# Projections and attention in one block, with the output projection split in two

## The edit

The bodies of the first two blocks become functions, and each engine runs both, one after the other, in one block. All tiles of the two stages are laid out by hand in shared rooms (`layouts`, left out here), and they share the 8 PSUM banks. The panels are taken in another order: the values of heads 4 to 7 come after the output gate; the output projection is cut into a half that reads the mLSTM heads (8 panels of 4 tiles), which runs at the start of the attention stage, and a half that reads the attention heads, which stays in the last block; the embedding projection is packed in two panels of 8 tiles and runs in and behind the last two turns. Pairs 0 and 1 are both loaded during the projections. The exponential is written in place. GpSimd adds the first half to the residual, the result of the embedding projection is kept in SBUF. Lines are shown without their common indentation.

```diff
-    for first in (0, A_Q, A_K, A_V, 3 * M_WIDTH):
+    values = [panel(w_in, 0, KD, A_V + j * P) for j in range(M_HEADS)]
+    for first in (0, A_Q, A_K):
         out += [panel(w_in, 0, KD, first + j * P) for j in range(M_HEADS)]
-    out += [panel(w_out, 0, KD, j * P) for j in range(KD)]
+    out += values[0:2] + [panel(w_in, 0, KD, 3 * M_WIDTH + j * P) for j in range(M_HEADS)] + values[2:4]
+    out += [panel(w_out, 0, M_HEADS, j * P) for j in range(KD)]
+    for g in range(KD // EMBEDS):
+        columns = w_proj[:, g * EMBEDS * P:(g + 1) * EMBEDS * P]
+        out.append(([columns[:, e * P:(e + 1) * P].rearrange("(k p) n -> p k n", p=P) for e in range(EMBEDS)], KD))
+    out += [panel(w_out, M_WIDTH, KD - M_HEADS, j * P) for j in range(KD)]
...
-    for j in range(KD):
-        out += [panel(w_gate, 0, KD, j * P), panel(w_proj, 0, KP, j * P)]
+    out += [panel(w_gate, 0, KD, j * P) for j in range(KD)]
...
 SyncE, projections
             if m == N_O + 1:
                 sp.wait_ge(normed, H)
                 sp.wait_ge(stage_stored[0], (STAGED.index(N_V) // 2 + 1) * 16)
                 pairs.load(sp, 0)
+                sp.wait_ge(stage_stored[1], (STAGED.index(N_V + 1) // 2 + 1) * 16)
+                pairs.load(sp, 1)
...
 TensorE, attention
+        def first_half(j):
+            n, f = OUT + j, FIRST_FILL[OUT] + j
+            pe.wait_ge(ring.split, n + 1)
+            pe.wait_ge(emptied, f - FILLS + 1)
+            pe.wait_ge(mix_split, M_HEADS)
+            three_products(nc, banks[:, f % FILLS, 0:Q], ring.w_hi(n), ring.w_lo(n), lambda k: mixm_hi[:, k, :], lambda k: mixm_lo[:, k, :],
+                           M_HEADS).then_inc(ring.filled, 1)
+        def embed(j):
+            n, e = EMB + j // EMBEDS, j % EMBEDS
...
+            three_products(nc, banks[:, 4 + j % 4, 0:OWN], lambda k: ring.w_hi(n)(e * KP + k), lambda k: ring.w_lo(n)(e * KP + k),
+                           lambda k: p_hi[:, k, :], lambda k: p_lo[:, k, :], KP).then_inc(ring.filled, 1)
...
         score(0)
         score(1)
+        for j in range(KD):
+            first_half(j)
+            if j == 2:
                 turn_values(0, 0)
+            if j == 5:
+                turn_values(0, 1)
         for n in range(ALL):
...
+            if n >= ALL - 2:
+                embed(2 * (n - ALL + 2))
+                embed(2 * (n - ALL + 2) + 1)
         weigh(ALL - 1)
+        embed(4)
+        embed(5)
         turn_heads(PAIRS - 1)
+        embed(6)
+        embed(7)
...
 ScalarE, attention
+        for j in range(KD):
+            ring.round_up(act, OUT + j + AHEAD)
+            if j == 1:
+                exps(0)
+            if j == 2:
+                pairs.round_queries(act, 1)
+                pairs.round_keys(act, 1, 0)
+            if j == 4:
+                exps(1)
+                pairs.round_keys(act, 1, 1)
...
+        keep_embedding(0)
+        keep_embedding(1)
         first_bank(ALL - 1)
...
 VectorE, attention
+        def first_half_out(j):
+            dve.wait_ge(ring.filled, FIRST_FILL[OUT] + j + 1)
+            nc.vector.tensor_copy(part[:, j, :], banks[:, (FIRST_FILL[OUT] + j) % FILLS, 0:Q]).then_inc(emptied, 1)
...
 GpSimd, attention
+        nc.gpsimd.tensor_tensor(h1[:], h1[:], part[:], ALU.add).then_inc(part_added, 1)
...
 rest_of_block, TensorE
             for j in range(KD):
-                product(OUT + j, begin(j)[:, 0:Q], lambda k: mix_hi[:, k, :], lambda k: mix_lo[:, k, :], KD)
+                product(OUT_LATE + j, begin(j)[:, 0:Q], lambda k: mix_hi[:, k, :], lambda k: mix_lo[:, k, :], KD - M_HEADS)
...
-                product(PLE + 2 * j + 1, begin(GATES + 2 * j + 1)[:, 0:OWN], lambda k: p_hi[:, k, :], lambda k: p_lo[:, k, :], KP)
```

More of the change, by code:

```diff
@@ L7 @@
+import math
 import numpy as np
@@ L126, in __init__ @@
         self.first = None
+        self.landed, pieces = [], [0] * RAW
+        for n, (rows, _) in enumerate(panels):
+            pieces[n % RAW] += len(rows) if isinstance(rows, list) else 1
+            self.landed.append(16 * pieces[n % RAW])
         self.loaded = [pools.sem(f"loaded{s}") for s in range(RAW)]
         self.upper, self.split, self.filled = pools.sems("upper split filled")
-        self.after = [fill_at(n, len(fills_of(n)) - 1) + 1 if n < OUT else FIRST_FILL[OUT] + n + 1 - OUT for n in range(len(panels))]
+        self.after = FIRST_FILL[1:]
     def slot(self, part, n):
@@ new lines, in place, with of_head, sync, load_x @@
+    def place(n, i):
+        return FIRST_FILL[n] + i - FIRST_FILL[N_K]
+    def of_head(r, step):
+        h, odd = divmod(r - 2 - step, 2)
+        return h if not odd and 0 <= h < H else None
+    SPREADS = {1: (0, 1, 2), 2: (3, 4, 5), 3: (6, 7)}
+    ROW_BANKS = (pC, pG, pX)
+    def sync(sp):
+        def load_x(b, k):
+            if b:
+                sp.wait_ge(x_split, (b - 1) * KD + k + 1)
+                sp.wait_ge(squared, (b - 1) * KD + k + 1)
+            sp.dma_start(x_in[:, k], xT[k * P:(k + 1) * P, b * BANK:(b + 1) * BANK]).then_inc(x_loaded[k], 16)
+        def load_w(k, first):
+            if first > M_WIDTH:
+                sp.wait_ge(wk_split, k + 1)
+            sp.dma_start(w_raw[:, k], w_in[k * P:(k + 1) * P, first:first + BANK]).then_inc(w_loaded[k], 16)
+        sp.dma_start(consts.all[:], columns).then_inc(constants_loaded, 16)
+        for k in range(KD):
+            load_x(0, k)
+            load_w(k, M_WIDTH)
+        for k in range(KD):
+            load_w(k, 2 * M_WIDTH)
+        for b in range(1, BLOCKS):
+            for k in range(KD):
+                load_x(b, k)
+        sp.wait_ge(wv_split, KD)
+        for n in range(RAW):
+            ring.load(sp, n)
+        for n in range(RAW, OUT_LATE + RAW):
+            ring.load(sp, n)
+            m = n - RAW - AHEAD - 1
+            if m in STAGED:
+                store(sp, m)
+            if m == N_O + 1:
+                sp.wait_ge(normed, H)
+                sp.wait_ge(stage_stored[0], (STAGED.index(N_V) // 2 + 1) * 16)
+                pairs.load(sp, 0)
+                sp.wait_ge(stage_stored[1], (STAGED.index(N_V + 1) // 2 + 1) * 16)
+                pairs.load(sp, 1)
+        for s in range(2):
+            sp.wait_ge(stage_stored[s], len(STAGED) // 2 * 16)
@@ new lines, in state, with fill @@
+                tiles = tiles_of(b)
+                for c in range(tiles):
+                    last = nc.tensor.matmul(state_bank(h), k_tok[:, h, c], v_tok[:, c, h], start=c == 0, stop=c == tiles - 1)
+                last.then_inc(stated, 1)
+        def fill(n, i):
+            f = fill_at(n, i)
+            b, first, width = fills_of(n)[i]
+            if i == 0:
+                pe.wait_ge(ring.split, n + 1)
+            if f >= FILLS:
+                pe.wait_ge(emptied, f - FILLS + 1)
+            elif f < 2:
+                pe.wait_ge(k_emptied, K_FILLS)
+            else:
+                pe.wait_ge(v_emptied, V_FILLS)
+            three_products(nc, pF[:, f % FILLS, 0:width], ring.w_hi(n), ring.w_lo(n),
+                           lambda k: x_hi[b][:, k, first:first + width], lambda k: x_lo[:, b, k, first:first + width],
+                           KD).then_inc(ring.filled, 1)
@@ new lines, in turn_rows @@
+        def turn_rows():
+            pe.wait_ge(exponent_done, BLOCKS)
+            pe.wait_ge(rstd_done, BLOCKS)
+            pe.wait_ge(v_emptied, V_FILLS)
+            for t in range(TILES):
+                nc.tensor.transpose(pG[0:H, t * P:(t + 1) * P], lf[:, 1 + t], ident[:])
+            nc.tensor.transpose(pG[0:H, TILES * P:(TILES + 1) * P], m_col[:, BLOCKS % 2], ident[:])
+            for t in range(TILES):
+                last = nc.tensor.transpose(pX[0:H, t * P:(t + 1) * P], gates[:, 1 + t, H:2 * H], ident[:])
+            last.then_inc(rows_turned, 1)
@@ new lines, in turn_own, with spread_row @@
+        def turn_own():
+            pe.wait_ge(own_ready, 1)
+            for i in range(TILES):
+                last = nc.tensor.transpose(pX[:, i * H:(i + 1) * H], u_own[:, i * P:(i + 1) * P], ident[0:H, 0:H])
+            last.then_inc(cols_turned, 1)
+        def spread_row(j):
+            if j == 0:
+                pe.wait_ge(masks_made, 3 + TILES + H)
+                pe.wait_ge(c_done, BLOCKS * H)
+                pe.wait_ge(cols_done, 1)
+            if j >= 3:
+                pe.wait_ge(spread_out, j - 2)
+            nc.tensor.matmul(ROW_BANKS[j % 3][:, 0:Q], one_head[:, j // 2], own_row[:, j % 2, :], start=True, stop=True).then_inc(spread, 1)
@@ new lines, in tensor @@
+        spread_roots(0)
+        for b in range(BLOCKS):
+            if b:
+                keys(b, 0)
+                sum_ahead(b - 1)
+                keys(b, 1)
+                turn_max(b - 1)
+                keys(b, 2)
+                spread_max(b - 1)
+                keys(b, 3)
+            for s in range(2 * TOK):
+                values(b, s)
+                if b and s == 0:
+                    state(b - 1)
+                if s in TURN_AFTER:
```

(169 more changed lines are left out.)

2225 lines of the change are left out of this document (1015 added, 1210 removed).

## What the kernel has to compute

```python
a = rmsnorm(h, g_mix[i])
z = a @ w_in[i]
...
mh = mlstm_chunkwise(mq, mk, mv, mi, mf)
mh = (head_layernorm(mh, g_mhead[i], M_HEADS) * jax.nn.sigmoid(mo.astype(jnp.float32))).astype(x.dtype)
...
ah = chunk_band_attention(aq, ak, av, rel_bias[i])
h = h + jnp.concatenate([mh, ah], axis=-1) @ w_out[i]
h = h + conv_glu_ffn(rmsnorm(h, g_ffn[i]), w_ffn_up[i], w_ffn_conv[i], b_ffn_conv[i], w_ffn_down[i])
gate = jax.nn.sigmoid((rmsnorm(h, g_ple[i]) @ w_ple_gate[i]).astype(jnp.float32)).astype(x.dtype)
h = h + (p[i] @ w_ple_proj[i]) * gate
return rmsnorm(h, g_final)
```

## Baseline

| | before |
|---|---|
| median of 3 runs | 740.57 us (740.53 to 744.0) |
| profiled execution | 740.73 us, span 739.0 us |
| PE busy | 680.2 us (92%) |
| DVE, ACT, POOL busy | 368.9, 360.7, 340.7 us |
| granted TensorE clock, cores 0 to 3 | 0.957 to 0.971 |
| granted TensorE clock, cores 4 to 7 | 0.923 to 0.929 |
| core spans | 722.0 to 739.0 us |

### Its profile

One profiled execution on the slowest core, in us unless ns is written; L12 is line 12 of the kernel. 1 busy time (PEld: TensorE's weight loads), 2 busy tenths in 40 slices (PEclk: granted clock), 3 DMA queues, 4 the chain that ended last, 5 costly groups with the idle time before them and its releaser, 6 DMA issues. The chain is left out here.

```text
span 739.0 us, 11933 instructions; the slowest of 8 cores (722.0 to 739.0 us)
## 1 busy us (share of the span) xinstructions
PE 680.2 (92%) x4652; PEld 632.8 (86%) x4652; DVE 368.9 (50%) x743; ACT 360.7 (49%) x633; POOL 340.7 (46%) x197
## 2 busy tenths in 40 slices
PE   5877999999999869999995899999999999999995
PEld 4667888888889758888895797999999999999995
DVE  5466374374343471577515466455555555232274
ACT  6365537537416532323124565457566665545462
POOL 3444105005004345433221451568777777798772
PEclk9978999999999979999999899888888888999997
DMA  8703103400002244232088930664756666576451
GB/s 239 229 1 86 29 1 101 130 1 1 0 1 66 78 122 108 59 96 75 24 252 225 244 118 1 189 169 114 195 155 166 170 171 157 147 206 185 136 144 57
DMA packets 122992, 85.88 MB, mean 116 GB/s; under 512 B 3252, under 2 KB 113716, under 8 KB 122420
## 3 DMA queue, kind: packets, MB, share of 16 engines
q1 hardware_dynamic: 122936, 85.11, 42.4%
HBM read 80.12 MB, written 4.98 MB: 115 GB/s over the span
## 5 line engine op out<-in xcount | busy, mean ns | idle before, releaser
L155 POOL TENSOR_TENSOR w_lo<-w_raw,w_hi 128x1024 fp32r<-128x1024 f32 (+1 forms) x108 | 241.1, 2244 | 172.7 <-ACT w_hi L149 172.3
L149 ACT ACTIVATE w_hi<-w_raw 128x1024 fp32r<-128x1024 f32 (+1 forms) x108 | 106.4, 987 | 76.3 <-PE inp_pF L78 48.7
L76 PE MATMUL rest_pF<-rest_x_hi,w_hi 128*128 128x258 f32 (+1 forms) x416 | 125.9, 303 | 2.8 <-POOL w_lo L155 2.0
L78 PE MATMUL rest_pF<-rest_x_hi,w_lo 128*128 128x258 f32 (+1 forms) x416 | 124.9, 300 | 0.0
L77 PE MATMUL rest_pF<-rest_x_lo,w_hi 128*128 128x258 f32 (+1 forms) x416 | 124.8, 300 | 0.0
L1148 POOL TENSOR_TENSOR all_mixed<-all_mixed 128x512 f32<-128x512 f32 x28 | 39.6, 1413 | 114.8 <-ACT all_mixed L615 114.8
L76 PEld LDWEIGHTS rest_pF<-rest_x_hi,w_hi 128*128 128x128 f32 x416 | 88.9, 214 | 3.6 <-issue 2.7
L77 PEld LDWEIGHTS rest_pF<-rest_x_lo,w_hi 128*128 128x128 f32 x416 | 89.0, 214 | 0.1
L78 PEld LDWEIGHTS rest_pF<-rest_x_hi,w_lo 128*128 128x128 f32 x416 | 89.0, 214 | 0.0
L78 PE MATMUL inp_pF<-w_hi,inp_x_lo 128*128 128x260 f32 x256 | 74.6, 292 | 0.0
L77 PE MATMUL inp_pF<-inp_x_lo,w_hi 128*128 128x258 f32 (+2 forms) x192 | 63.8, 332 | 0.0
(11 more groups left out here) (300 smaller groups left out, 1725.6 us busy)
## 6 DMA issues: line engine op xcount, KB each, us to landing
w_raw<-w_ffn_up SPq DMA_DIRECT2D x44, 512.0 KB, 4.5
w_raw<-w_in SPq DMA_DIRECT2D x20, 512.0 KB, 4.6
all_early<-xT SPq DMA_DIRECT2D x32, 256.0 KB, 4.1
w_raw<-w_ffn_down SPq DMA_DIRECT2D x16, 512.0 KB, 5.0
w_raw<-w_in SPq DMA_DIRECT2D x16, 256.0 KB, 7.1
w_raw<-w_out SPq DMA_DIRECT2D x8, 512.0 KB, 7.4
w_raw<-w_ple_gate SPq DMA_DIRECT2D x8, 512.0 KB, 4.3
zA<-inp_stage SPq DMA_DIRECT2D x8, 416.0 KB, 5.2
```

Of the source, the lines that this page charges most:

```text
L76: nc.tensor.matmul(out, w_hi(k), x_hi(k), start=start and k == 0, stop=False)
L78: last = nc.tensor.matmul(out, w_lo(k), x_hi(k), start=False, stop=stop and k == kt - 1)
L149: self.nc.scalar.activation(self.slot(0, n)[:, 0:kt, :], self.raw[:, n % RAW, 0:kt, :], ACT.Copy).then_inc(self.upper, 1)
L155: self.nc.gpsimd.tensor_tensor(self.slot(1, n)[:, 0:kt, :], self.raw[:, n % RAW, 0:kt, :], f32(self.slot(0, n)[:, 0:kt, :]), ALU.subtract) ...
```

## Measured

New time over old: 1.0117, so slower.

| | before | after |
|---|---|---|
| median | 741.47 us (731.24 to 744.0) | 745.61 us (742.7 to 756.8) |
| runs behind it | 11 | 11 |
| ratio, 95% interval | | 1.0117 (1.0068 to 1.0166) |

What follows compares the result with a forecast made beforehand. TensorE was taken to bound the kernel up to the attention, with waits around and inside it. Waits 10.3, slow stretches 4.5 and tail 3, against 3 of costs, net about 15 us: 740.6 to 725.6; predicted 725.5 us, range 718 to 732.

Steps and rivals of the forecast that it cites:

- The 2.5 us at the barrier, the 5.4 us for data and the 2.4 us for an exponential go: 10.3 us: Around and inside the attention: TensorE's waits at the block change, for pair 1's data and for an exponential go, 10.3 us.
- 4.5 us come back from stretches at half clock: After the two long waits around the attention: TensorE's slow stretches give back 4.5 us, an estimate.
- The tail gives 3 us and the shorter panels cost 3 us: Tail's work moved into the last turns gives about 3 us; shorter output panels and GpSimd's extra addition cost 3 us (estimate).
- The halves of the output projection keep TensorE's work the same: Output projection: cutting it into two halves leaves TensorE's work unchanged, as does moving the embedding projection.
- The strongest other way: Loads of two pairs and weight panels land late, ScalarE stands in first half: 745 us; slower by over 0.5%: 0.03.
- Its second part: In the strongest other way, half panels run at VectorE's and ScalarE's pace, 2 us each where TensorE needs 1.5.
- TensorE is busy in every stretch of 10 us before 390 us: Up to the attention: the kernel is bound by TensorE, busy in every 10 us stretch before 390 us.

## Afterwards

### Why the prediction was wrong

The prediction was 725.5 us, 15 us faster; it was 745.6 us, slower by 1.2%.

**The main cause of the outcome is that the new order asks for more ahead of the first pair's turns than the DMA engines bring in time, and that each engine takes its work in a fixed order, so that one piece not yet there stops it.** Among what is asked for early are two embedding panels and two output panels, rounded by ScalarE ahead of the first pair's turns, though TensorE needs them only in and behind the last turns, tens of us later. The DMA engines are near saturation at that time: on core 2, in five of the six stretches of 10 us from 380 to 440 us their busy share is 0.88 to 1.04, at 215 to 288 GB/s. After the change TensorE stood twice: 5.9 us, while ScalarE stood 10.61 us for a panel of the first half queued behind the loads of the second pair of heads (pair 1), and 7.1 us, while VectorE stood 9.45 us for the halo's bias (which the first pair's fifth turn adds) and the embedding input, issued behind those late panels. After it had stood, its granted clock was at half for a while (a mean of 0.75 from 400 to 410 us, 0.71 from 430 to 440 us).

What shows it are the variants. With the halo's bias issued five panels earlier, VectorE's stop went. With the values and bias of the second pair issued four panels later, TensorE's 5.9 us became 0.3. With both, and the other late loads moved forward too, both stops went, and TensorE waited 12.6 us for ScalarE, which now stood 11.29 us in front of an embedding panel's rounding. Four such variants, which only changed which load comes first, took 742.4 to 744.6 us. With those roundings put into the last two turns of the second and third pairs, the embedding input rounded one pair later and the last two panels loaded behind the fourth pair, all on top of the reordered loads, the kernel took 730.3 us (0.9999 of the kernel before, where the same order without it had 1.0136), TensorE's waits from 385 to 440 us on core 2 fell to 1.3 us, and the attention stage was 75.0 us where the change had 92.0. TensorE's work and the DMA engines' were the same. Which of these three parts gives how much, and whether they would do without the reordered loads, was not run.

Point by point:

- *The 2.5 us at the barrier, the 5.4 us for data and the 2.4 us for an exponential go: 10.3 us.* This step failed. The barrier's 2.5 us did go, and the attention started 4.1 us sooner. The wait for data didn't go but moved and grew: 5.9 us in the first half of the output projection, where ScalarE stood 10.61 us for a panel, and 7.1 us in the first pair's turns, where VectorE stood 9.45 us for the halo's bias and the embedding input. All waits from 385 to 440 us rose from 9.4 to 14.2 us on core 2. The 2.4 us for an exponential were a wait of three cores (3.2, 0.7 and 2.4 us on cores 1, 3 and 4) and not of the other five, so it was no term of every core's path. The prediction took the earlier load of pair 1 as enough, though the 94% DMA share and 281 GB/s of the stretch that it cited showed a transfer limit: a load issued earlier there pushes another one back. Nor did it count what else the new block asks for early, two embedding panels, two of the late output panels, the embedding input and the residual.
- *4.5 us come back from stretches at half clock.* This failed with it. The clock did fall after TensorE had stood, as was argued, but with two stops there were 17.0 us at half from 400 to 440 us where there had been 10.2, which costs at most 3.4 us instead of giving 4.5. When the stops were taken away, the clock was 1.00 over the whole attention stage.
- *The tail gives 3 us and the shorter panels cost 3 us.* The second was too small: it measured 8.0 us. Everything behind the output projection should have been shorter by the embedding matmuls moved out of it (about 50; 86 such matmuls fill 10 us, so 5.8 us) and was 2.2 us longer, 8.0 us lost. TensorE's waits explain most of that: in this stage of core 2 they were 5.9 us before and 11.9 after, 6.0 us more, and the wait for the low part of the normed input alone rose from 0.7 to 8.1 us. The clock fell with it, to 0.70 from 500 to 510 us and 0.83 from 700 to 710 us, where it had been 1.00. The last half-projection takes 1.7 us a panel where a full one took 3.2, so VectorE's 2.3 to 2.6 us for one operation beside GpSimd no longer hides. That cause is read from the traces only. Putting the additions of squares behind the low parts didn't shorten the wait and made the kernel 8 us slower, since ScalarE then stood 11.6 us for the norm and could round no weights. Of the 3 us expected from the tail, the change of block behind the attention kept its wait (1.7 us before, 1.9 after); only the stretch at half clock around it (0.52 from 460 to 470 us before) went.
- *The halves of the output projection keep TensorE's work the same.* Right: the second half is 97 matmuls in the trace where the whole was 192, and took 13.8 us, with 12.0 us of TensorE's time, where the whole one took 25.3.
- *The strongest other way: the loads don't land in time, ScalarE stands in the first half, 745 us.* This is what happened, to 0.6 us of the time. Slower had been given a chance of 0.03. It named one place, and the larger stop was one it didn't name, the turns of the first pair. Its second part, half panels at 2 us each, didn't happen: the second half's eight panels ran at 13.8 / 8 = 1.7 us. So the mechanism was named and the closeness of the time is in part luck.
- *TensorE is busy in every stretch of 10 us before 390 us.* It is not: on the same core it was busy for 5.3 us from 260 to 270 us and 6.0 us from 30 to 40 us. No term of the sum rests on it.

In-order work decided three times in this case, each time at the first thing in an engine's program that wasn't ready: the 4.9 us of ScalarE in the kernel before, the 10.6 us after, and the 11.6 us for the norm in the variant with the moved sums.

What stays open is why the repaired variant is only as fast as the kernel before. In the profiles its core 2 is 7.3 us shorter (720.2 against 727.5 us): 3.9 us by the earlier start of the attention, 4.9 us in attention and output projection (88.7 against 93.6 us), less 1.5 us in all that follows. But each profile is a single execution. Over the runs on the repaired variant's chip the median core of a run took 723.7 us, where the kernel before took 724.7 (medians of 10 and 13 runs), and the medians of the whole time are equal at 730.3 and 730.2 us. So of the 7.3 us about 1 us is left for a typical core, and nothing for the slowest.

### What to carry to other kernels

When work is moved ahead, write down for each in-order engine what it must have received before it may do the next critical thing, and put the preparation of data needed late behind the critical work of that engine. Where the DMA engines are already busy nearly all the time, as here at a share of 0.88 to 1.04, an earlier load isn't free: it moves another one back, and the sum of waits is what has to be predicted, not the one wait that was removed. When four reorderings of loads give nearly the same time and the stop only moves, look for what they share, and test that.

### What the runs showed of the hardware

VectorE takes five times as long for one operation beside GpSimd at the start of the feed-forward. The timeline of core 2 after the change, with the same form of operation three times, and GpSimd's under it:

```profile
499.41 0.47 DVE L1940 SCALAR_TENSOR_TENSOR rest_x_lo<-att_h,all_consts,rest_x_hi 128x258 fp32r<-128x258 f32 x1
...
500.48 2.27 DVE L1940 SCALAR_TENSOR_TENSOR rest_x_lo<-att_h,all_consts,rest_x_hi 128x258 fp32r<-128x258 f32 x1
...
505.17 2.56 DVE L1940 SCALAR_TENSOR_TENSOR rest_x_lo<-att_h,all_consts,rest_x_hi 128x258 fp32r<-128x258 f32 x1
```

```profile
499.90 7.54 POOL L164 TENSOR_TENSOR w_lo<-w_raw,w_hi 128x1024 fp32r<-128x1024 f32 x3 [1.03 <-ACT w_hi L158]
```

It takes 0.47 us before GpSimd's three subtractions begin and 2.27 and 2.56 us beside them, which is about the length of one subtraction, 7.54 / 3 = 2.5 us. The Trainium skill, "SBUF — State Buffer", section "Who interferes with whom", has an instruction of VectorE with two SBUF inputs contend with a GpSimd instruction that reads SBUF, over a shared pair of ports that is an exclusive lock; this trace agrees.

The other thing is how much the DMA engines moved when they were nearly always busy with all eight cores at work. On core 2 of the repaired variant they moved 256 to 288 GB/s in each stretch of 10 us from 390 to 440 us, at a busy share of 0.84 to 1.09. The Trainium skill, "DMA: Bandwidth & Descriptors", section "Specifications", states about 358 GB/s of HBM bandwidth for a core; the most found in such a stretch from 370 to 450 us, over all cores and all profiles of this case, was 349 GB/s (core 0 after the change, 410 to 420 us), so as a ceiling it agrees, and as the rate to plan with the measured one is lower.
